# VectorE splits weight chunks one chunk less far ahead than ScalarE in the stages before the experts

**Trace summary.** One profiled execution on the slowest core, in us unless ns is written; L12 is line 12 of the kernel. 1 busy time (PEld: TensorE's weight loads), 2 busy tenths in 40 slices (PEclk: granted clock), 3 DMA queues, 4 the chain that ended last, 5 costly groups with the idle time before them and its releaser, 6 DMA issues.

```text
span 2027.4 us, 31997 instructions
## 1 busy us (share of the span) xinstructions
PE 1863.9 (92%) x10920; PEld 1604.7 (79%) x10920; DVE 1473.5 (73%) x1764; ACT 1245.3 (61%) x1603; POOL 167.2 (8%) x227
## 2 busy tenths in 40 slices
PE   6968888999989989888789999999999999999994
PEld 6968768999979767886568888888888888888883
DVE  7478426665488577644279898898889889888884
ACT  6556315443367245323278887878888788887873
POOL 3001101000024331020200000000000000000001
PEclk9979898999989989898889999999999999999997
DMA  7534667954544480376389999999999999999993
GB/s 276 197 129 151 241 242 277 391 167 136 168 146 157 164 314 9 106 245 233 130 304 377 369 379 362 388 366 382 360 373 378 364 381 359 380 373 361 384 368 136
DMA packets 151104, 558.73 MB, mean 276 GB/s; under 512 B 16496, under 2 KB 16496, under 8 KB 149568
## 3 DMA queue, kind: packets, MB, share of 16 engines
q1 hardware_dynamic: 139248, 508.58, 68.4%
q10 hardware_dynamic: 6832, 28.44, 3.5%
q0 software_dynamic: 4896, 20.18, 2.7%
HBM read 520.61 MB, written 36.52 MB: 275 GB/s over the span
## 4 chain that ended last, share of the span: by engine, by line
PE 77%; issue 8%; DVE 7%; DMA 4%; ACT 4%; POOL 1%; POOLq 0%; SPq 0%; ACTq 0%; DVEq 0%
PE ps L1703 23%; PE ps L1705 23%; PE ps L1704 23%; DVE w_lo L1093 2%; DMA raw<-in_stream 2%; ACT w_hi L694 2%; PE ps L2118 1%; PE ps L2003 1%; POOL rt L2162 1%; PE ps L1802 1%; PE ps L1833 1%; PE ps L1849 1%; DMA y_rows<-ye 1%; PE ps L1734 1%; PE ps L1824 0%
## 5 line engine op out<-in xcount | busy, mean ns | idle before, releaser
L1604 DVE TENSOR_TENSOR w_lo<-raw,w_hi 128x1024 fp32r<-128x1024 f32 x672 | 786.6, 1221 | 50.8 <-ACT w_hi L1023 49.3
L1023 ACT ACTIVATE w_hi<-raw 128x1024 fp32r<-128x1024 f32 x672 | 704.2, 1060 | 139.3 <-PE ps L1705 123.3
L1093 DVE TENSOR_TENSOR w_lo<-raw,w_hi 128x1024 fp32r<-128x1024 f32 x212 | 269.2, 1283 | 205.6 <-ACT w_hi L694 204.8
L1703 PE MATMUL ps<-w_hi,xe_hi 128*128 128x512 f32 x896 | 358.2, 400 | 4.7 <-DVE w_lo L1604 4.7
L1705 PE MATMUL ps<-w_hi,xe_lo 128*128 128x512 f32 x896 | 354.5, 396 | 0.0
L1704 PE MATMUL ps<-w_lo,xe_hi 128*128 128x512 f32 x896 | 354.0, 395 | 0.0
L694 ACT ACTIVATE w_hi<-raw 128x1024 fp32r<-128x1024 f32 x212 | 220.5, 1051 | 162.6 <-PE ps L1705 98.2
L1703 PE MATMUL ps<-h_hi,w_hi 128*128 128x288 f32 x928 | 284.2, 306 | 20.2 <-DVE h_lo L1119 15.0
L1704 PE MATMUL ps<-h_lo,w_hi 128*128 128x288 f32 x928 | 278.6, 300 | 0.0
L1705 PE MATMUL ps<-h_hi,w_lo 128*128 128x288 f32 x928 | 277.5, 299 | 0.0
L1703 PEld LDWEIGHTS ps<-w_hi,xe_hi 128*128 128x128 f32 x896 | 168.9, 189 | 43.1 <-DVE w_lo L1604 5.1
(11 more groups left out here) (396 smaller groups left out, 2537.1 us busy)
## 6 DMA issues: line engine op xcount, KB each, us to landing
raw<-in_experts SPq DMA_DIRECT2D x672, 512.0 KB, 5.5
raw<-in_stream SPq DMA_DIRECT2D x261, 512.0 KB, 4.4
rest<-in_stream SPq DMA_DIRECT2D x28, 512.0 KB, 5.0
x_rows<-zeros ACTq DMA_DIRECT2D x1, 13824.0 KB, 58.6
out_ssd_s<-s_new ACTq DMA_DIRECT2D x16, 512.0 KB, 7.3
xs<-x_rows POOLq DMA_DIRECT2D x9, 512.0 KB, 4.8
y_rows<-ye POOLq DMA_DIRECT2D x9, 512.0 KB, 7.5
out_k<-kmem ACTq DMA_DIRECT2D x2, 1024.0 KB, 6.6
```

The source lines that it names most:

```text
L1023: act.activation(w_hi[:, (NSPLIT + p) % HL, :], raw[:, slot, :], ACT.Copy) \
L1093: dve.tensor_tensor(w_lo[:, o % HL, :], landing_place(k), w_hi[:, o % HL, :].bitcast(F32), ALU.subtract).then_inc(lo_done, 1)
L1604: dve.tensor_tensor(w_lo[:, (NSPLIT + p) % HL, :], raw[:, (NRING + p) % RAW, :], w_hi[:, (NSPLIT + p) % HL, :].bitcast(F32), ALU.subtract) \
L1703: pe.matmul(out, l_hi, r_hi, start=start, stop=False)
```

**Starting point.**

| what | value |
| --- | --- |
| time, median of 3 runs | 2032.39 us (2020.48 to 2036.37) |
| the profiled execution's own time | 2029.11 us |
| its span | 2027.4 us |
| PE busy | 1863.9 us (92%) |
| DVE busy | 1473.5 us (73%) |
| ACT busy | 1245.3 us (61%) |
| PE busy from 0 to 1000 us | 884.86 us (sum of ten stretches of 100 us) |
| L1093 (`w_lo` before the experts) | x212, mean 1283 ns; idle before it 205.6 us, nearly all until ACT `w_hi` L694 |
| L694 (`w_hi` before the experts) | x212, mean 1051 ns; idle before it 162.6 us, 98.2 us of it until PE |
| share of the chain that ended last | DVE `w_lo` L1093 2%, ACT `w_hi` L694 2%, DMA `raw<-in_stream` 2% |

**Task.**

```
h = rms_norm(x, norm_mix[i])
y, rec_new, conv_new = rglru_block(h, ...)  or  ssd_block(h, ...)   # h @ w_in, ..., y @ w_out
x = x + y
x = x + mem_attend(rms_norm(x, norm_mem[i]), mk, mv, mem_w_q[i], mem_w_o[i])
h = rms_norm(x, norm_ffn[i])
x = x + swiglu(h, ffn_w1[j], ffn_w3[j], ffn_w2[j])                 # layer 0
x = x + moe_swiglu(h, moe_router[j], moe_w1[j], moe_w3[j], moe_w2[j])  # layer 1
```

**Modification.**

`lo_upto` in VectorE's `ready` and `act_read` gets a smaller bound: one chunk less than `AHEAD`, but never less than what the group itself needs. ScalarE's calls are as they were. Calls of `lo_upto` that don't go through these two helpers are unchanged.

```diff
+            def behind(g):
+                return max(ORDER[NEED[g]], AHEAD[g] - 1)
+
             def ready(key, n=512, rows=P):
                 g = KEY[key]
-                lo_upto(AHEAD[g])
+                lo_upto(behind(g))
                 dve.wait_ge(full, g + 1)
                 return bank(g, n, rows)
 
             def act_read(key):
 
-                lo_upto(AHEAD[KEY[key]])
+                lo_upto(behind(KEY[key]))
                 dve.wait_ge(act_freed, FREED[KEY[key]][1])
```

**Effect.** New time over old: 0.9862, so faster.

The changed kernel took 2002.36 us (median of 4 runs, 1993.48 to 2005.59), the kernel before beside it 2026.43 us (4 runs). The medians differ by 24.1 us. The ratio on record is 0.9862, with a 95% interval of 0.9827 to 0.9897: faster by 1.4%, some 28 us.

A forecast was written before the change was run, and what follows sets the result against it. The prediction took a closed ScalarE-VectorE loop, not always TensorE, to bound the kernel where the change acts. Gains of 18.5 us less costs of 7 us made 11.5 us faster: 2021 us, range 2006 to 2035.

The forecast's parts named there:

- The main cause: Residual and convolution stages: ScalarE and VectorE form a closed loop, opened when VectorE asks for a chunk made one turn earlier.
- the term for the early stages: Convolution stage: its loop, turning in 4.83 us, loses about 1.0 us in each of about five turns, 5 us.
- The residual term: Where the RG-LRU output projection is added: turns of 3.47 us become some 2.2 us, eight turns give 10 us.
- The other drains: Attention output of layer 0 and end of the dense FFN: about 3.5 us gained together.
- The costs: Losses set against the gain: 4 us value stage of layer 1, 2 us attention, 1 us state stage, 7 us in all.
- The value stage of layer 1: Started with one low half fewer, TensorE has twelve more products of 0.39 us at most behind the stall, 4 us lost.
- The two attentions: Low halves coming after the attention's last read instead of before it cost about 1 us in each layer, 2 us.
- The other side: State stage: raw slots given back one group later delay loads, eight sequences at 4 us, 32 us, 2050 us; slower chance 0.05.

**Why the prediction was wrong in size.**

The prediction named 2021 us with a range of 2006 to 2035, and gave "faster by over 1%" a chance of 0.17; the time was 2002.36. It said about 11.5 us faster; the interval of the ratio says 21 to 35 us (1.03% and 1.73% of 2030 us).

**The main cause was right.** Before the change VectorE made, ahead of every read, the low half of the very chunk whose high half ScalarE made in the same turn, and ScalarE made that high half only after VectorE's read of the turn before. So the two engines stood in each other's way in turns, while TensorE's results lay ready. Taking the low half from one turn earlier opens the loop: VectorE's idle time ahead of its low halves fell from 205.6 to 82.0 us. The proof is the kernel in which both engines were held back by one chunk in layer 0. Where no cap limits the lead, VectorE's was the same as in the changed kernel, but the loop was closed again: a turn of the gate stage took 3.06 us, and the kernel 0.9987 of the time before (0.9961 to 1.0013), against 0.9862 for the change.

**The step that failed is the term for the early stages**, put as "the convolution loop loses about 1.0 us in each of about five turns, 5 us". The two stages before the recurrence gained 15.3 us between them, and with the smaller bound in them alone the kernel took 2015.29 us, 15 us less. The saving in one convolution turn was sized well (4.61 us fell to 3.53), but it was counted for the five turns in which the chain that ended last ran through the loop; there are seven, worth 7.5 us. And the loop had run since the first gate tile: gate turns of 3.05 us each, where 1.5 us are enough, left VectorE a backlog of tiles that TensorE had finished. No wait of TensorE shows that while it builds up, since TensorE was busy throughout (5.00 of every 5 us from 80 to 125). It came due when TensorE had to wait for the end of the convolution. The gate stage, 7.8 us of the 15.3, was not in the sum at all.

**The residual term was a little too small.** Behind the RG-LRU, 10 us were forecast from eight turns of 3.47 us that become 2.2. The turn became 2.13 us, and with the residual stages changed alone the first attention score came 13.3 us earlier. By VectorE's last residual add 11.2 us of it were there; the other 2.1 came in the query stage, which no longer crept behind the loop at a mean granted clock of 0.68. In the kernel before, the critical chain shows what the lower clock costs: 0.24 us from product to product behind the partly idle stretch from 334 to 341 us, against 0.13 us at full clock. The Trainium skill (TensorE: Matmul & The Clock Gate, "What's actually happening") says that the array runs at 1.2 or at 2.4 GHz and that activity releases the throttle. The rows agree on the two levels, and on the release at that place, where the clock was back at 1.00 from 348 to 356 us; in the SSD layer they don't bear the release out, as the last section shows.

**The other drains were put at half.** For the attention output of layer 0 and the dense FFN 3.5 us were forecast, with no row behind them; with the residual stages changed alone they gave 4.2 and 0.8 us, and the SSD output, which the sum left out, 2.0 us.

**The costs were nearly right in sum, with one in the wrong place.** Seven us were forecast, and 8.6 show. The value stage of layer 1 was to lose 4 us (twelve products of 0.39 us are 4.7, not 4); it lost 2.9, by its last eviction at 189.8 us against 186.9 with the smaller bound in the early stages alone. The two attentions were to lose 1 us each from low halves made after the last read. In layer 0 the stretch from the first score to the first FFN activation is 76.6 us both with the change and with the residual stages changed alone, so that cost nothing. In its place the last query chunk cost 3.7 us in layer 1 and 2.0 us in layer 0, where the last eviction came 5.20 us behind the one before it instead of 3.20. In the query stages a cap holds the lead to the last chunk that the stage needs, and one less than the cap leaves this chunk until the seventh of eight reads.

**The other side did not come.** The prediction's strongest rival was that raw slots given back one group later would delay the loads of the state stage by 4 us in each of eight sequences, a price that no row gave, 32 us in all. The DMA share stayed at 1.00 there, and the stage took 162.4 us against 170.3.

Put together from the runs: 15.3 us from the early stages and 20.3 from the residual stages, less 2.9, 3.7 and 2.0 for the three stalls, make 27.0 us, against 26.6 in the profiled executions and 28 by the ratio. That the sum comes so close is in part luck: the 7.9 us gained in the state stage and the 10.6 us lost behind it, where the clock was low (told in the last section), nearly cancel in these two executions, and neither is shown to be the change's.

**What to carry to other kernels.**

When one engine makes the first half of a product's input and another the second, and each also serves the results, let the second run one item less far ahead than the first; with equal leads each waited here for the other once per item, though both were far ahead of the consumer. Count such a loop over every stage in which it turns, not over the part of the critical chain that shows it: a fully busy TensorE hides a backlog of reads until somebody needs the last one. And where a cap already limits the lead, lowering it further can take away what the next group needs: here that cost 3.7 and 2.0 us at the ends of the two query stages. Sparing the capped groups gave 1987.21 us, but most of the 15 us between it and the changed kernel goes with the clock in the SSD layer, and is not shown to come from the spared groups.

**What the runs showed of the hardware.**

In the SSD layer, behind the state stage, some profiled executions show TensorE at the lower clock for some 20 us in which it was busy nearly all the time. In the changed kernel the clock had been 1.00 from 705 to 711 us, then TensorE was busy for 3.74 of 6 us at a mean clock of 0.69, and then came this stretch:

```profile
717.00:735.00 18.00, 17.84 (x100) 15.53 (x99) 5.79 (x15) 5.70 (x20) 0.00 (x0) 0.50 0.02 7
```

and the kernel with only the gate and convolution stages changed, whose SSD layer is ordered as before:

```profile
739.00:757.00 18.00, 17.45 (x102) 15.29 (x101) 6.55 (x17) 5.54 (x20) 0.00 (x0) 0.50 0.00 1
```

with only the residual stages changed the same stretch of the program ran at 1.00:

```profile
729.00:747.00 18.00, 16.22 (x139) 12.55 (x139) 10.18 (x25) 8.91 (x29) 0.00 (x0) 1.00 0.17 66
```

The granted clock is the third number from the end, 0.50 (1.2 GHz) against 1.00 (2.4 GHz). From the last z activation to the group norms, the three executions with such a stretch (these two and the one with both engines held back) took 77.1, 76.7 and 78.4 us, the three without it 66.5, 66.5 and 65.5 us: 10 to 13 us more. It came in kernels whose SSD layer is ordered as before and in one where it isn't, so the moved low halves are not needed for it. A difference of that size also separates executions of one and the same kernel: ten of the kernel with only the residual stages changed lie at 2000.62 to 2007.1 and at 2014.29 to 2017.51 us, with none between; that these are the same two cases is likely but not shown, as only one of them was profiled. What sets it off was not found, and whether the kernel that spares the capped groups meets it more rarely is open too: its four executions were all between 1984.79 and 1987.81 us.
